# First two weight units computed side by side while the tokens arrive, with their squares summed on VectorE

## The edit

Transfers: the second pair of token chunks is now issued behind weight unit 0, the third and fourth pair behind unit 1, and the constants behind unit 2. TensorE takes units 0 and 1 together: chunks 0 to 3 of both, then 4 and 5 of both, then 6 and 7 of both, in two banks; the table of biases and `feature_sum` come behind them. ScalarE runs a one-column Sqrt as its first work, and makes highs, squares and the `w_hi` of units 0 and 1 in another order. VectorE adds the squares (seven additions, the first of them of the first two squares) in place of GpSimd (a memset and eight additions), and its copy of the bias table stands behind the `w_lo` of unit 2; its two memsets of `u_pad` and `g_raw` stand at its start.

```diff
@@ -431,7 +431,6 @@
 
             load_x(0)
             sp.dma_start(vec[:], t["vectors"]).then_inc(vec_in, 16)
-            load_x(1)
 
             def load(slot, src, q):
 
@@ -465,9 +464,11 @@
                 load(r % RING, {"block": w_in, "cmp": w_cmp}[kind][n] if kind != "gates" else w_gates[:, n * 4 * P:(n + 1) * 4 * P],
                      r // RING)
                 if r == 0:
+                    load_x(1)
+                if r == 1:
                     load_x(2)
                     load_x(3)
-                if r == 1:
+                if r == 2:
                     sp.dma_start(cst[:], t["consts"]).then_inc(cst_in, 16)
 
             stage("out", t["w_out"])
@@ -541,7 +542,7 @@
                     pe.wait_ge(evacuated, b - 3)
 
             def feature_sum(name, n=S):
-                pe.wait_ge(summed, SUM0[name] + 9)
+                pe.wait_ge(summed, SUM0[name] + (7 if name == "mix" else 9))
                 nc.tensor.matmul(bank[7][:, 0:n], const("ones"), acc[:, 0:n], start=True, stop=True).then_inc(stat_done, 1)
 
             def dense(name, hi, lo, operand, norm=None, n=S, tail=0, read=None):
@@ -694,12 +695,6 @@
                              made=FC * f if first else None, wait=f_lo)
 
 
-            pe.wait_ge(rel_in, 16)
-            pe.wait_ge(cst_in, 16)
-            nc.tensor.matmul(bank[6][0:8, 0:S], onehot[0:32, S:S + 8], onehot[0:32, 0:S], start=True,
-                             stop=True).then_inc(bias_psum, 1)
-
-
             def in_values(idx):
 
                 pe.wait_ge(v_ready, idx + 1)
@@ -821,8 +816,27 @@
                         last = nc.tensor.transpose(bank[5 + half][:, qb * P:(qb + 1) * P], cmp_p[:, at:at + P], ident)
                 last.then_inc(n_turned, 1)
 
-            i = 0
+
+            for ks in (range(4), (4, 5), (6, 7)):
+                for r in range(2):
+                    pe.wait_ge(w_lo_made, r + 1)
+                    for k in ks:
+                        pe.wait_ge(op_lo, R0["mix"] + k + 1)
+                        at = r * UNIT + k * P
+                        for m, (w, o) in enumerate(((w_hi, h_hi), (w_lo, h_hi), (w_hi, h_lo))):
+                            last = columns_by_half(in_bank(r), w[:, at:at + P], o, k * S, S, k == 0 and m == 0, k == KC - 1 and m == 2)
+                    if ks[-1] == KC - 1:
+                        last.then_inc(w_used, 1)
+            pe.wait_ge(rel_in, 16)
+            nc.tensor.matmul(bank[6][0:8, 0:S], onehot[0:32, S:S + 8], onehot[0:32, 0:S], start=True,
+                             stop=True).then_inc(bias_psum, 1)
+            pe.wait_ge(cst_in, 16)
+            feature_sum("mix")
+
+            i = 2
             for r, (kind, n) in enumerate(IN_ORDER):
+                if r < 2:
+                    continue
                 if kind == "cmp":
                     cmp_unit(r, n)
                     continue
@@ -833,10 +847,8 @@
                     if n == 0:
                         continue
                 else:
-                    unit(r // RING, r % RING, in_bank(i), range(KC), h_hi, h_lo, True, True, made=R0["mix"] if r == 0 else None,
+                    unit(r // RING, r % RING, in_bank(i), range(KC), h_hi, h_lo, True, True,
                          within=(lambda: nsa_scores(0)) if n == 13 else None)
-                if r == 0:
-                    feature_sum("mix")
                 if i < 22 and values_of(i - 1) is not None:
                     in_values(values_of(i - 1))
                 if kind == "gates":
@@ -1414,12 +1426,36 @@
                 dst = cut(sq_x, half) if p == 0 else cut(sq, 1)
                 nc.scalar.activation(both(dst), pair_of(x, p, half), ACT.Square).then_inc(x_squared, 1)
 
+            def mix_high(c):
+                act.wait_ge(x_in[c // 2], 16)
+                nc.scalar.activation(cut(h_hi, c), cut(x, c), ACT.Copy, scale=col("mix_norm_pre", c)).then_inc(op_hi, 1)
+
+            def mix_square(c):
+                if c >= 2:
+                    act.wait_ge(summed, max(c - 2, 1))
+                nc.scalar.activation(cut(sq, c % 2), cut(x, c), ACT.Square).then_inc(squared, 1)
+
+
+            act.wait_ge(bias_fill, 1)
+            nc.scalar.activation(rB[:, 0:1], r_bias[:, 0:1], ACT.Sqrt, scale=0.0)
             act.wait_ge(vec_in, 16)
-            for c in range(KC):
-                act.wait_ge(x_in[c // 2], 16)
-                chunk("mix", c, c, "mix_norm_pre")
-                if c % 4 == 3:
-                    split("in", 0, 4, c // 4)
+            mix_high(0)
+            mix_high(1)
+            mix_square(0)
+            split("in", 0, 4, 0)
+            mix_square(1)
+            mix_high(2)
+            mix_high(3)
+            split("in", 0, 4, 1)
+            mix_square(2)
+            mix_square(3)
+            mix_high(4)
+            mix_high(5)
+            mix_square(4)
+            mix_high(6)
+            mix_high(7)
+            for c in range(5, KC):
+                mix_square(c)
             act.wait_ge(cst_in, 16)
 
 
@@ -1982,18 +2018,37 @@
                 dve.wait_ge(v_turned, i + 1)
                 V.tensor_copy(dst, bank[b][:, 0:n].rearrange("p (b f) -> p b f", f=P)).then_inc(v_stored, 1)
 
-            V.memset(r_bias[:, 0:P], NEG).then_inc(bias_fill, 1)
-            dve.wait_ge(vec_in, 16)
-            for c in range(KC):
+            def mix_low(c):
                 dve.wait_ge(x_in[c // 2], 16)
                 lo_part("mix", c, "mix_norm_pre")
-                if c % 4 == 3:
-                    split("in", 0, 4, c // 4)
-            dve.wait_ge(cst_in, 16)
-            dve.wait_ge(bias_psum, 1)
-            V.tensor_copy(r_bias[0:8, P:HBM_BIAS], bank[6][0:8, :]).then_inc(bias_sb, 1)
+
+            def mix_add(c):
+                dve.wait_ge(squared, c + 1)
+                if c > 1:
+                    dve.wait_ge(summed, c - 1)
+                V.tensor_tensor(acc[:], cut(sq, 0) if c == 1 else acc[:], cut(sq, c % 2), add).then_inc(summed, 1)
+
+            V.memset(r_bias[:, 0:P], NEG).then_inc(bias_fill, 1)
             V.memset(u_pad[:], 0.0).then_inc(pad_done, 1)
             V.memset(g_raw[:], 0.0).then_inc(pad_done, 1)
+            dve.wait_ge(vec_in, 16)
+            mix_low(0)
+            mix_low(1)
+            split("in", 0, 4, 0)
+            mix_add(1)
+            mix_low(2)
+            mix_low(3)
+            split("in", 0, 4, 1)
+            mix_add(2)
+            mix_add(3)
+            mix_low(4)
+            mix_low(5)
+            mix_add(4)
+            mix_low(6)
+            mix_low(7)
+            for c in range(5, KC):
+                mix_add(c)
+            dve.wait_ge(cst_in, 16)
 
 
             def gates_by_token():
@@ -2118,6 +2173,8 @@
                     V.tensor_scalar(p, p, nsa_col(2, s, half), gate[:, g:g + 1], mult, mult).then_inc(n_scaled, 1)
 
             split("in", 0, 4, 2)
+            dve.wait_ge(bias_psum, 1)
+            V.tensor_copy(r_bias[0:8, P:HBM_BIAS], bank[6][0:8, :]).then_inc(bias_sb, 1)
             steps.done(factor("mix"))
             dve.wait_ge(pad_done, 2)
             V.tensor_tensor(cmp_fold[:], const("ident", P, 0, GW), const("ident", P, GW, P), add).then_inc(fold_made, 1)
@@ -2593,8 +2650,6 @@
                         G.tensor_tensor(acc[:, cols], acc[:, cols], sq[:, 0:cols.stop - cols.start], add).then_inc(summed, 1)
                         i += 1
 
-            sum_chunks("mix")
-
             pool.wait_ge(bias_sb, 1)
             pool.wait_ge(bias_fill, 1)
             pool.dma_start(bias_dram, r_bias[0:8, :]).then_inc(bias_out, 16)
```

More of the change, by code:

```diff
@@ L106 @@
 WHOLE = {"post_x": 4, "post_ffn": 7}
-NORMS = [("mix", 8, 9, 1), ("mem", 8, 9, 1), ("post_mix", 8, 9, 1), ("xq", 8, 0, 1), ("post_x", 12, 13, 2), ("gu0", 0, 0, 1),
+NORMS = [("mix", 8, 7, 1), ("mem", 8, 9, 1), ("post_mix", 8, 9, 1), ("xq", 8, 0, 1), ("post_x", 12, 13, 2), ("gu0", 0, 0, 1),
          ("post_ffn", 9, 10, 2), ("gu1", 0, 0, 1), ("pw1", 8, 9, 1), ("ln_mean", 0, 0, 1), ("ln_var", 0, 0, 1), ("gu2", 8, 9, 1),
```

## The program it belongs to

```python
def rms_norm(x, gain):
    xf = x.astype(jnp.float32)
    y = xf * lax.rsqrt(jnp.mean(xf * xf, axis=-1, keepdims=True) + NORM_EPS)
    return (y * gain.astype(jnp.float32)).astype(x.dtype)
...
h = rms_norm(x, mix_norm_pre[l])
...
jnp.split(h @ w_in, IN_OFFSETS, axis=-1)
```

## The kernel as it stood

| | |
|---|---|
| time, median of 3 runs | 2820.86 us (2818.56 to 2824.28) |
| the profiled execution's own time | 2815.65 us |
| its span | 2813.9 us |
| PE busy | 2761.1 us (98%) |
| DVE busy | 1454.2 us (52%) |
| ACT busy | 1076.9 us (38%) |
| POOL busy | 247.3 us (9%) |
| PE in the chain that ended last | 93% |
| mean granted TensorE clock | 0.992 |

### Its profile

How to read it: one execution, slowest core, us unless ns; L and a number is a source line. 1 busy time by engine, 2 the same in 40 slices (tenths; PEclk the granted TensorE clock), 3 DMA queues, 4 the chain that set the end, 5 groups by cost and what they waited for, 6 DMA issues and landing times.

```text
span 2813.9 us, 56255 instructions
## 1 busy us (share of the span) xinstructions
PE 2761.1 (98%) x23426; PEld 2633.6 (94%) x23426; DVE 1454.2 (52%) x1911; ACT 1076.9 (38%) x1581; POOL 247.3 (9%) x211
## 2 busy tenths in 40 slices
PE   7999999999999999999999999999999999999997
PEld 7976998999999999997699999999999987999997
DVE  6686753644326444348764443334444367544433
ACT  4465524422224322246642232224443246432321
POOL 2010201000000000018610000000000000100000
PEclk9999999999999999999999999999999999999999
DMA  5320331222332233321122223342323332222232
GB/s 204 105 76 16 120 106 46 91 97 97 97 103 80 95 99 93 100 90 61 38 76 97 97 93 93 103 151 100 99 95 98 98 125 86 76 95 99 89 97 70
DMA packets 75161, 263.96 MB, mean 94 GB/s; under 512 B 8388, under 2 KB 8516, under 8 KB 74752
## 3 DMA queue, kind: packets, MB, share of 16 engines
q1 hardware_dynamic: 69408, 248.93, 27.1%
q10 hardware_dynamic: 4608, 8.39, 0.8%
q0 software_dynamic: 992, 4.42, 0.5%
HBM read 253.29 MB, written 8.42 MB: 93 GB/s over the span
## 4 chain that ended last, share of the span: by engine, by line
PE 93%; DVE 3%; ACT 2%; issue 1%; DMA 0%; SPq 0%; POOLq 0%; POOL 0%; DVEq 0%; ACTq 0%
PE bank L516 81%; PE bank L1127 2%; PE bank L569 1%; PE bank L633 1%; PE bank L1267 1%; PE bank L762 1%; PE bank L1287 1%; PE bank L871 1%; PE bank L1299 0%; PE bank L1080 0%; PE bank L887 0%; DVE w_lo L1841 0%; PE bank L921 0%; PE bank L1060 0%; DMA cst<-in_consts 0%
## 5 line engine op out<-in xcount | busy, mean ns | idle before, releaser
L516 PE MATMUL bank<-h_hi,w_hi 128*128 128x256 f32 x4720 | 931.1, 279 | 1.1 <-DVE w_lo L1841 0.8
L516 PE MATMUL bank<-h_hi,w_lo 128*128 128x256 f32 x4720 | 922.2, 277 | 0.0
L516 PE MATMUL bank<-h_lo,w_hi 128*128 128x256 f32 x4720 | 921.9, 277 | 0.0
L1841 DVE TENSOR_TENSOR w_lo<-w_raw,w_hi 128x1024 fp32r<-128x1024 f32 x468 | 577.4, 1237 | 367.7 <-ACT w_hi L1343 194.1
L516 PEld LDWEIGHTS bank<-h_hi,w_hi 128*128 128x128 f32 x4720 | 714.6, 188 | 11.9 <-issue 8.1
L516 PEld LDWEIGHTS bank<-h_hi,w_lo 128*128 128x128 f32 x4720 | 713.2, 188 | 0.0
L516 PEld LDWEIGHTS bank<-h_lo,w_hi 128*128 128x128 f32 x4720 | 712.8, 188 | 0.0
L1343 ACT ACTIVATE w_hi<-w_raw 128x1024 fp32r<-128x1024 f32 x468 | 477.0, 1050 | 231.0 <-PE bank L516 161.9
L1861 DVE TENSOR_TENSOR t<-bank,rB 128x512 f32<-128x512 f32 x260 | 179.1, 690 | 506.8 <-PE bank L516 504.0
L516 PE MATMUL bank<-a_lo,w_hi 128*128 128x256 f32 x1716 | 334.2, 276 | 0.0
L516 PE MATMUL bank<-a_hi,w_hi 128*128 128x256 f32 x1716 | 334.1, 276 | 0.0
(11 more groups left out here) (327 smaller groups left out, 2548.6 us busy)
## 6 DMA issues: line engine op xcount, KB each, us to landing
w_raw<-in_w_gu SPq DMA_DIRECT2D x220, 512.0 KB, 3.2
w_raw<-in_w_dn SPq DMA_DIRECT2D x80, 512.0 KB, 3.6
w_raw<-in_w_dn SPq DMA_DIRECT2D x40, 384.0 KB, 3.1
w_raw<-in_w_pw SPq DMA_DIRECT2D x24, 512.0 KB, 3.3
w_raw<-in_w_in SPq DMA_DIRECT2D x22, 512.0 KB, 4.3
w_raw<-in_w_xkv SPq DMA_DIRECT2D x16, 512.0 KB, 3.3
w_raw<-in_w_kv SPq DMA_DIRECT2D x16, 512.0 KB, 3.3
stick_qkv<-t ACTq DMA_DIRECT2D x24, 256.0 KB, 2.0
```

What stands on the lines that cost most here:

```text
L516: last = nc.tensor.matmul(dst[:, c:c + HALF], w, o[:, at + c:at + c + HALF], start=start and c == 0, stop=stop, skip_group_check=True)
L1841: V.tensor_tensor(cut(w_lo, slot, UNIT), cut(w_raw, slot, UNIT), cut(w_hi, slot, UNIT).bitcast(f32), sub).then_inc(w_lo_made, 1)
```

## Expected

TensorE was taken to bound the kernel: 6 us gained by the end of the sum, part given back through a stall of about 1 us, unit 3 5 us earlier and the rest shifted; 2815.8 us, between 2812.5 and 2819.5.

## Timing with the edit

Change in run time: -0.13%.

The changed kernel takes 2817.26 us (median of 20 runs, 2811.60 to 2821.38) against 2821.20 us of the kernel before (20 runs, 2816.53 to 2825.17). The ratio is 0.9987, with an interval of 0.9981 to 0.9993: some 3.9 us, or 0.13%, faster. In microseconds the interval is about 2.0 to 5.4.

What follows compares the result with a forecast made beforehand.

Steps and rivals of the forecast that it cites:

- a start near 9.8: Kernel start: unit 0's split done by about 9.8 us, TensorE starting there instead of at 14.8.
- a lead of 5 us at unit 3: Start of weight unit 3: 5 us earlier than before, after a TensorE stall of about 1 us.
- the program behind it shifted as a whole: Everything after unit 3: the rest of the program follows shifted by the 5 us gained there.
- the wait for the constants, until 14.81 us: Kernel start before the change: TensorE did nothing until the constants were in at 14.81 us.
- VectorE without GpSimd beside it: First token chunks: h_lo falls towards 0.74 us, the additions fit in and chunks stay ahead of TensorE.
- Two units side by side, table and sum: Units 0 and 1 end near 22.6 us, bias table and sum near 24.4, against 30.3 before: 6 us gained.
- the slow pace: Start of units 0 and 1: slow clock of the first five microseconds adds about 2.3 us to 10.5 warm.
- What is given back: Ahead of unit 3: root and reciprocal start only behind both units, so TensorE stalls about 1 us.
- this chain: Sum, root, reciprocal, reading unit 0's bank, unit 3's w_lo: from 23.5 us to 30.6.
- The mis-sized term: Unit 2, ahead of unit 3: takes 5.3 us from 24.4, so ends at 29.7 us.
- The way to the other side: Units 0 and 1 starved by VectorE and late weights, ending near 29: 2823 us; slower by over 0.2% given 0.05.

## Looking back

### Why the prediction was right, and where a step was off

**The main cause.** TensorE bounds the kernel, and the change lets it begin its first weight product at 10.10 us instead of 16.61, so that the fourth unit of weights (unit 3) starts at 31.27 instead of 35.79 us. With the table of biases and its wait for the constants put back ahead of the two units and all else as changed, the first weight product began at 17.63 us and unit 3 at 38.81, and nothing of the gain was left. The forecast said this: a start near 9.8, a lead of 5 us at unit 3, and the program behind it shifted as a whole. The median fell by 3.94 us, from 2821.20 to 2817.26, where a fall of 5 us was forecast. By the interval of the measured ratio the kernel is 2.0 to 5.4 us faster, so the whole times can't tell the forecast's 5 us from the 3.6 us that the traces show behind the start.

**The start: right, and no single wait explains it.** The forecast put the late start down to the wait for the constants, until 14.81 us. But in the kernel before unit 0's `w_lo` was finished only at 16.05 us (13.76 + 2.29), so without that wait TensorE could have begun just 0.56 us sooner than 16.61, an estimate from these rows. The early start takes the table and its wait behind the units, unit 0's split ahead of the later tokens on ScalarE and VectorE, and unit 0's transfer ahead of them. With the split of units 0 and 1 behind the first four chunks of tokens TensorE began at 13.70 us and unit 3 at 35.32, so nearly all was gone. With the old order of the transfers it began at 11.99 and unit 3 at 34.13; of these 2.86 us at unit 3, 0.97 is a longer slow stretch of TensorE and not the transfers. The early table load on ScalarE wasn't tested by itself; at its old place, behind the first tokens, it would end at 6.27 us (4.99 + 1.28) where ScalarE now starts its first high at 5.72, so it is worth about half a microsecond at most, an estimate.

**VectorE without GpSimd beside it: right in size, minor in worth.** The forecast had VectorE's `h_lo` fall to 0.74 us once GpSimd no longer adds the squares. One took 0.745 us by itself, two in a row 1.41 to 1.42, where four in a row had taken 6.17 before; unit 0's `w_lo` fell from 2.29 to 1.23. With the squares added by GpSimd again `h_lo` took 1.72 and unit 1's `w_lo` 2.30 us, and yet TensorE waited only once, for 0.35 us, and unit 3 started only 0.82 us later. The Trainium skill, page "SBUF — State Buffer", section "Who interferes with whom", says that a VectorE instruction with two SBUF inputs contends with a GpSimd instruction that reads SBUF. This case's traces agree: both operations read two tiles of SBUF, and unit 1's `w_lo` took 2.30 us instead of 1.22 while GpSimd's additions ran.

**Two units side by side, table and sum: right as a sum.** They were forecast to end near 24.4 us, and unit 2 started at 24.46. The start was 0.3 us late; both units took 12.85 us where 12.8 was forecast, and table and sum 1.51 where 1.8 was. Inside the units two errors cancel: the slow pace was taken at five microseconds and ended after 3.1, at 13.20, and a pair at full speed took 0.235 us instead of 0.218. The short slow stretch was luck, as it lasted 5.7 us in a kernel whose first 12 pairs of matmuls are the same. Taking the two units one after the other, with all else as changed, moved unit 3 by 1.28 us, but six slow pairs more are about 1.2 us of that, and the waits for tokens came to only 0.29 us. So the side-by-side order was not shown to be worth more than 0.29 us, in a run whose long slow stretch gave the tokens time to come; at full pace it stays open.

**What is given back: foreseen, with a term mis-sized and one missed.** The forecast had TensorE wait about 1 us ahead of unit 3, because the root, the 3.33 us reciprocal and the reading of unit 0's bank stand ahead of that unit's `w_lo`. It gave this chain 7.1 us from the start of the sum of features at 23.5, and so 30.6. The chain took 7.23 us, but the sum started at 23.90, so `w_lo` was done at 31.13; this later sum is most of what the lead of 4.52 us lacks of 5. The wait was there, 0.80 us, and not longer, because unit 2 ended later too. The mis-sized term is the length of a unit: the forecast took 5.3 us, from 0.109 us per matmul, and unit 2 took from 24.46 to 30.47 us, where the idle time begins: 6.0 us, with its slower first pairs and the end of its last matmul. The 0.109 divides a window's length by the matmuls that touch it, those cut by its edges too; start to start, a matmul takes 0.113. The missed term is what follows the wait. Behind it a pair of matmuls took 0.236 us instead of 0.227, up to the compressed blocks, and the four units took 22.70 us instead of 21.77. So the lead fell from 4.52 to 3.59 us, and the forecast that the rest of the program follows shifted by the lead at unit 3 failed by that 0.93 us. With unit 3's split moved ahead of the reciprocal, and nothing else, the wait was gone, the four units took 21.76 us, and the lead at the same matmul was 5.34 us. So removing the wait took the slower pace with it, and the two together cost 1.75 us in this pair of traces. Why a wait changes the pace isn't shown.

**The way to the other side didn't happen.** The forecast's other outcome was a kernel slower than before, with VectorE too late for TensorE in both units. Starved units would have needed TensorE to catch up with VectorE. Between 10.10 and 22.95 us it never waited in the changed kernel, and with GpSimd's additions back it waited once, 0.35 us.

### What to carry to other kernels

At the head of a TensorE-bound kernel, look at what its very first instruction waits for, and whether its operands need it: here a small side product waited until 14.81 us for the largest early transfer, though it reads another tile that was in at about 6 us. Then look at what would bind next. Here that was the first weights' `w_lo`, done at 16.05 us, so the gain came only from an order of transfers, of the splitting engines' work and of TensorE's own work that all served the same first product. Then follow the chain that was pushed back: a reciprocal of 3.35 us ahead of a weight split became a new wait of 0.80 us, and moving one split of 1.2 us ahead of it was worth 1.75 us. For a change of 0.1% read the times of the same event in both traces, since whole runs of this kernel differ by 10 us.

### What the runs showed of the hardware that was not expected

- **The full clock has two paces.** The same matmuls of 256 columns go at 0.227 or 0.236 us a pair, both at a granted clock of 1.00, the higher of the two levels. These rows of the changed kernel, from ahead of the wait and from behind it, are 0.23 and then 0.23 to 0.24 apart; over the four units it is 21.77 against 22.70 us.

```profile
25.55 0.39 PE L517 MATMUL bank<-h_hi,w_hi 128*128 128x256 f32 x2
25.78 0.39 PE L517 MATMUL bank<-h_hi,w_lo 128*128 128x256 f32 x2
...
31.59 0.40 PE L517 MATMUL bank<-h_hi,w_lo 128*128 128x256 f32 x2
31.82 0.40 PE L517 MATMUL bank<-h_lo,w_hi 128*128 128x256 f32 x2
```

  The pace changed only where TensorE's stream was broken (a wait, a matmul of another shape), and in either direction: a wait of about 0.80 us took it from 0.227 to 0.236 in five kernels, one of 0.60 us took it from 0.236 to 0.227 where the units ran one by one, and one of 0.35 us left it at 0.227 with the squares on GpSimd. What decides it wasn't found.

- **The slow pace at the start lasts 3 to 6 us where the first matmuls are the same.** A pair takes 0.43 us at first, which is 256 columns in 0.213 us and so the lower of the two clock levels (1.2 GHz against 2.4), though the profile's clock column reads 1.00 there. It lasted from 10.10 to 13.20 us with the whole change, from 9.96 to 14.38 with unit 3's split ahead, from 9.90 to 15.60 with the units one by one, from 11.99 to 18.00 with the old transfers. TensorE was idle before in each. The matmuls of these kernels are alike over the first 12 pairs. That is 7 to 14 slow pairs, which cost up to 1.4 us more in one kernel than in another. What decides the length isn't shown. The Trainium skill, page "TensorE: Matmul & The Clock Gate", section "What's actually happening", says that the number of slow matmuls varies from run to run of one kernel; these traces, one for each of four kernels alike in their first matmuls, agree with it.

- **The clock elsewhere moves as much time as this change.** Between 1370 and 1430 us, where TensorE is busy for only 54 of 60 us, the granted clock was 0.89 in one profile and 0.80 in the other, and 4.02 us of lead went there (from 1.87 ahead to 2.15 behind). Over 20 runs of the changed kernel a mean clock of 0.994 went with 2811.60 us and one of 0.989 with up to 2821.38.
